# Five tiles of x brought in feature-major, their token scales spread by three products of diagonals

## The diff under test

For tiles 9, 11, 13, 14 and 15 the host supplies a second copy of x, feature-major, in float32. It is loaded into one of two pages and multiplied by the gain on GpSimd. The token-major tile is still loaded, for its mean square alone. The token's scale is written as a sum of three bfloat16 parts, each put on a diagonal; three TensorE products of a matrix of ones with these diagonals give the scales of all tokens in each partition, and one VectorE multiplication writes h. The two pages come from those that held the first gb and u weights, the mask's temporary moves to the last page of the layer norm's output, the layer norm of a tile is issued in the next tile's turn, and its variance is one VectorE operation instead of two. x tiles are requested earlier.

```diff
--- before.py
+++ after.py
@@ -132,6 +132,7 @@
 NTB = 4
 NPG = 25
 EPS = 1e-6
+FM_TILES = (9, 11, 13, 14, 15)
 POOL_WINDOWS = (2, 4, 8, 16)
 C_XA, C_GA, C_U, C_V, C_GB, C_Q, C_GC = 0, 1024, 2048, 3072, 4096, 5120, 6144
 PG_B = 8192
...
@@ -183,7 +186,8 @@
     ident = sb("ident", [128, 128], BF16)
     ones_bf = sb("ones_bf", [128, 128], BF16)
     oss = sb("oss", [128, 8], BF16)
-    small = sb("small_c", [128, 112], F32)
+    small = sb("small_c", [128, 128], F32)
+    rsplit = sb("rsplit", [128, 4], BF16)
     accl = sb("accl", [128, 1024], BF16)
     accl_s = [(accl[:, i * 512:(i + 1) * 512], Buf("accl%d" % i)) for i in range(2)]
     jk = sb("jk", [128, 512], BF16)
@@ -193,7 +197,7 @@
     ps = es.enter_context(nc.psum_tensor("ps", [128, 8, 512], F32))
     memf = mem[:].bitcast(F32)
     lng, lnb = small[:, 0:8], small[:, 8:16]
-    gbr, pscale, cinv = small[:, 16:40], small[:, 40:48], small[:, 48:112]
+    gbr, pscale, cinv, gpre = small[:, 16:40], small[:, 40:48], small[:, 48:112], small[:, 112:128]
 
     def vb(off, n):
         return mem[:, off // 2:off // 2 + n]
@@ -501,6 +505,61 @@
         both = vb(p * PG_B, 8192).rearrange("p (k t) -> p k t", k=16)
         nt_dma(i, both[:, :, (i % 4) * 128:(i % 4 + 1) * 128], hT_b[i])
 
+    fm_p, fm_b = {}, {}
+    dg_b = [accl_s[0][1], accl_s[1][1]]
+
+    def fm_load(i):
+        n = FM_TILES.index(i)
+        s = n % 2
+        if n < 2:
+            fm_p[s] = dyn()
+            fm_b[s] = nbuf("xf%d" % s, fm_p[s])
+        xf, g = page_f(fm_p[s]), gpre.rearrange("p (k t) -> p k t", t=1).to_broadcast([128, 16, 128])
+        dma_sp(xf, xf_d[n * 128:(n + 1) * 128, :], writes=[fm_b[s]], sem="d_xf%d" % s)
+        xv = xf.rearrange("p (k t) -> p k t", k=16)
+        for q in range(4):
+            r = slice(q * 4, q * 4 + 4)
+            P.op("pool", lambda e, r=r: e.tensor_tensor(out=xv[:, r], in0=xv[:, r], in1=g[:, r], op=ALU.mult),
+                 reads=[fm_b[s], small_b], writes=[fm_b[s]])
+
+    def fm_rstd(i):
+        z = FM_TILES.index(i) % 2
+        x_a(i, (1,))
+        stb = st_x[ST_SSX + i]
+        rstd_of(sc(ST_SSX + i), sc(ST_SSX + i), stb)
+        x_load(i + 4)
+        c = (ST_VM, ST_VM + 4)[z]
+        spb = Buf("rsp")
+        P.op("dve", lambda e: e.tensor_copy(out=sc(c), in_=sc(ST_SSX + i)), reads=[stb], writes=[spb])
+        for q in range(2):
+            P.op("dve", lambda e, q=q: e.tensor_copy(out=rsplit[:, 2 * z + q:2 * z + q + 1], in_=sc(c + q)),
+                 reads=[spb], writes=[spb])
+            P.op("dve", lambda e, q=q: e.tensor_scalar(out=sc(c + q + 1), in0=rsplit[:, 2 * z + q:2 * z + q + 1],
+                                                       scalar1=sc(c + q), scalar2=-1.0, op0=ALU.subtract,
+                                                       op1=ALU.mult), reads=[spb], writes=[spb])
+        for q in range(3):
+            P.op("dve", lambda e, q=q: e.tensor_scalar(out=accl[:, z * 512 + q * 128:z * 512 + q * 128 + 128],
+                                                       in0=ident[:], scalar1=sc(c + q), scalar2=None,
+                                                       op0=ALU.mult), reads=[spb, id_b], writes=[dg_b[z]])
+
+    def fm_norm(i):
+        n = FM_TILES.index(i)
+        s = n % 2
+        b = v_bank(i, 0)
+        fns = [mm(psb(b, 0, 128), ones_bf[:], accl[:, s * 512 + a * 128:s * 512 + a * 128 + 128], a == 0, a == 2)
+               for a in range(3)]
+        P.group("pe", fns, reads=[dg_b[s], stat_b], writes=[bank[b]])
+        xv = page_f(fm_p[s]).rearrange("p (k t) -> p k t", k=16)
+        rv = psb(b, 0, 128).rearrange("p (k t) -> p k t", k=1).to_broadcast([128, 16, 128])
+        both = vb(HT[i // 4][0] * PG_B, 8192).rearrange("p (k t) -> p k t", k=16)
+        dst = both[:, :, (i % 4) * 128:(i % 4 + 1) * 128]
+        P.op("dve", lambda e: e.tensor_tensor(out=dst, in0=xv, in1=rv, op=ALU.mult),
+             reads=[fm_b[s], bank[b]], writes=hT_b[i])
+        if n + 2 >= len(FM_TILES):
+            drop(fm_p[s])
+        else:
+            fm_load(FM_TILES[n + 2])
+
     def x_load(i, waits=()):
         if i < NTT:
             nt_load(i, xrows(i), waits=waits)
@@ -516,11 +575,12 @@
                                            accum_out=sc(ST_VS + tt)), reads=bks, writes=[stb, junk_b])
         P.op("act", lambda e: e.activation(out=junk, in_=pv, func=AF.Square, scale=1.0 / 32,
                                            accum_out=sc(ST_VQ + tt)), reads=bks, writes=[stb, junk_b])
-        P.op("dve", lambda e: e.tensor_tensor(out=sc(ST_VT + tt), in0=sc(ST_VS + tt), in1=sc(ST_VS + tt),
-                                              op=ALU.mult), reads=[stb], writes=[stb])
-        P.op("dve", lambda e: e.tensor_tensor(out=sc(ST_VR + tt), in0=sc(ST_VQ + tt), in1=sc(ST_VT + tt),
-                                              op=ALU.subtract), reads=[stb], writes=[stb])
-        rstd_of(sc(ST_VR + tt), sc(ST_VR + tt), stb)
+        P.op("dve", lambda e: e.tensor_scalar(out=sc(ST_VR + tt), in0=sc(ST_VS + tt), scalar1=sc(ST_VS + tt),
+                                              scalar2=sc(ST_VQ + tt), op0=ALU.mult, op1=ALU.subtract),
+             reads=[stb], writes=[stb])
+        P.op("act", lambda e: e.activation(out=sc(ST_VR + tt), in_=sc(ST_VR + tt), func=AF.Sqrt, scale=-1.0,
+                                           bias=sc(ST_EPS)), reads=[stb], writes=[stb])
+        P.op("dve", lambda e: e.reciprocal(out=sc(ST_VR + tt), in_=sc(ST_VR + tt)), reads=[stb], writes=[stb])
         P.op("dve", lambda e: e.tensor_scalar(out=vn_v(tt), in0=pv, scalar1=sc(ST_VS + tt),
                                               scalar2=sc(ST_VR + tt), op0=ALU.add, op1=ALU.mult),
              reads=bks + [stb], writes=[vn_b[tt]])
@@ -608,7 +668,7 @@
         v_bn(tt, 0)
     drop(*VN, dyn=False)
     take(*VN)
-    vn_b += [nbuf("vn%d" % tt, VN[tt // 4]) for tt in range(NTT)]
+    vn_b += [nbuf("vn%d" % tt, VN[tt // 4]) for tt in range(12)]
     for part in range(2):
         for tt in range(3):
             v_mm(tt, 1, 0, part)
@@ -634,7 +694,7 @@
     wt = {}
 
     def sgu_load():
-        p = dyn()
+        p = VN[3]
         wt["p"] = p
         wt["b"] = [nbuf("wtmp", p), nbuf("triu", p)]
         dma_sp(vf(p * PG_B, 1024), sgu_wt_d, writes=[wt["b"][0]], sem="d_m0")
@@ -648,7 +708,9 @@
         P.op("dve", lambda e: e.tensor_tensor(out=wsT, in0=wtmp,
                                               in1=triu.rearrange("p (h t) -> p h t", h=1).to_broadcast([128, 8, 128]),
                                               op=ALU.mult), reads=wt["b"], writes=[wsT_b])
-        drop(p)
+        drop(p, dyn=False)
+        take(p)
+        vn_b.extend([nbuf("vn%d" % tt, p) for tt in range(12, NTT)])
 
     def sgu_bias(half, b):
         fns = [mm(psb(b, q * 128, (q + 1) * 128), ones_bf[:], wsT[:, half * 4 + q, :], True, True)
@@ -660,40 +722,49 @@
                 out=tsg[:, h, :], in0=psb(b, q * 128, (q + 1) * 128), scalar=lnb[:, h:h + 1], in1=tsg[:, h, :],
                 op0=ALU.mult, op1=ALU.add), reads=[bank[b], tsg_b, small_b], writes=[tsg_b])
 
+    x_load(8)
+    x_load(9)
     for tt in range(4, NTT):
         v_mm(tt, 0, 0)
+        if tt + 1 in FM_TILES:
+            fm_norm(tt + 1)
+        if tt > 4:
+            v_ln(tt - 1)
         v_mm(tt, 0, 1)
         if tt == 4:
             v_mm(tt, 1, 0)
-        if tt + 1 < NTT:
+        if tt + 1 < NTT and tt + 1 not in FM_TILES:
             x_pe(tt + 1)
         if tt == 4:
             x_a(6, (2,))
+            x_load(10)
+            fm_load(FM_TILES[0])
             v_bn(3, 1)
             v_bn_end(3)
+        elif tt + 2 in FM_TILES:
+            fm_rstd(tt + 2)
         elif tt + 2 <= NTT:
             x_a(tt + 2)
+            x_load(tt + 6)
         if tt + 2 == NTT:
             x_dma(NTT)
         if tt > 4:
             v_mm(tt, 1, 0)
         v_mm(tt, 1, 1)
-        v_ln(tt)
-        if tt + 4 <= NTT:
-            x_load(tt + 4)
+        if tt == NTT - 1:
+            v_ln(tt)
+        if tt == 5:
+            sgu_load()
+            fm_load(FM_TILES[1])
+        if tt == 7:
+            sgu_mask()
+        if tt in (8, 9):
+            sgu_bias(tt - 8, v_bank(tt + 3, 1))
         if tt + 4 > NTT:
             drop(xt_p[tt % NX])
             if tt == NTT - 1:
                 drop(xt_p[0])
             pump(1, cap=8)
-        if tt == 5:
-            sgu_load()
-        if tt == 7:
-            sgu_mask()
-            pump(1, waits=[xt_b[3].wtok])
-            pump(1)
-        if tt in (8, 9):
-            sgu_bias(tt - 8, v_bank(tt + 3, 1))
     wdone(("v", 0, 0), ("v", 0, 1), ("v", 1, 0), ("v", 1, 1))
     drop(PS0, PS1, dyn=False)
     take(PS0, PS1)
@@ -1358,6 +1429,7 @@
     }
     cols = np.concatenate([f(sgu_ln_g)[0].reshape(8, 128).T, f(sgu_ln_b)[0].reshape(8, 128).T,
                            f(branch_norm)[0].reshape(24, 128).T, f(pool_scale)[0].reshape(8, 128).T], axis=1)
+    gcol = f(norm_pre)[0].reshape(16, 128).T
     in_maps = []
```

(7 more changed lines are left out.)

## The program it belongs to

```python
h = rmsnorm(x, norm_pre)                      # x: (4, 4096, 2048)
proj = h @ w_in                               # columns xa | ga | u | v | gb | q | gc, 1024 each
k_m, v_m = split(rmsnorm(mem, mem_norm) @ w_kv)
ya = pool_mixer(xa) * silu(ga)                # causal means over windows 2, 4, 8, 16
yb = u * (tril(W_s) layernorm(v) + b_s) * silu(gb)   # in chunks of 128 tokens, 8 heads
yc = memory_cross_attention(q, k_m, v_m) * silu(gc)
y = concat(rmsnorm(ya), rmsnorm(yb), rmsnorm(yc))
out = x + rmsnorm(y @ w_out, norm_post)
```

## The kernel as it stood

| | |
|---|---|
| median of 3 runs | 1243.49 us (1243.32 to 1243.79) |
| profiled execution | 1243.65 us, span 1241.8 us |
| TensorE busy | 1215.6 us, 98% of the span |
| VectorE, ScalarE, GpSimd busy | 493.4, 465.3, 216.2 us |
| chain that ended last | TensorE 93%, VectorE 2%, ScalarE 2% |
| v stage, transposes of tile 6 to the last v matmul | 68.8 to 149.2 us |
| granted TensorE clock, all cores | 0.998 to 0.999 |

### One profiled run, no edit

How to read it: one execution, slowest core, us unless ns; L and a number is a source line. 1 busy time by engine, 2 the same in 40 slices (tenths; PEclk the granted TensorE clock), 3 DMA queues, 4 the chain that set the end, 5 groups by cost and what they waited for, 6 DMA issues and landing times.

```text
span 1241.8 us, 17876 instructions; the slowest of 8 cores (1239.5 to 1241.8 us)
## 1 busy us (share of the span) xinstructions
PE 1215.6 (98%) x6248; PEld 583.4 (47%) x6248; DVE 493.4 (40%) x789; ACT 465.3 (37%) x863; POOL 216.2 (17%) x206
## 2 busy tenths in 40 slices
PE   5989999999999999999999999999999999999997
PEld 3445444444444455555554444444444444444444
DVE  5477533322323333444443233333332544343434
ACT  4277633422222223222225555555632232222222
POOL 1000001121121011211121101111232222222222
PEclk9999999999999999999999999999999999999999
DMA  9866512653325351645435541442695483544341
GB/s 217 223 184 166 101 56 69 117 96 63 63 60 85 77 103 44 106 85 93 93 65 102 85 85 31 78 89 68 164 208 137 163 278 90 156 149 114 90 115 68
DMA packets 50937, 137.82 MB, mean 111 GB/s; under 512 B 22785, under 2 KB 35201, under 8 KB 37137
## 3 DMA queue, kind: packets, MB, share of 16 engines
q0 software_dynamic: 7632, 50.86, 25.2%
q1 hardware_dynamic: 43218, 85.83, 23.2%
HBM read 153.39 MB, written 29.36 MB: 147 GB/s over the span
## 4 chain that ended last, share of the span: by engine, by line
PE 93%; DVE 2%; ACT 2%; issue 1%; DMA 1%; POOL 0%; DVEq 0%; SPq 0%; POOLq 0%; ACTq 0%
PE ps L280 92%; PE ps L283 1%; DMA mem_pages<-x 1%; DVE mem_pages L400 1%; ACT mem_pages L394 0%; ACT mem_pages L1068 0%; ACT L1068 0%; DVE stat L1063 0%; DVE stat L561 0%; ACT stat L257 0%; DVE mem_pages L1114 0%; DVE mem_pages L1206 0%; POOL mem_pages L751 0%; ACT L770 0%; POOL accl L751 0%
## 5 line engine op out<-in xcount | busy, mean ns | idle before, releaser
L280 PE MATMUL ps<-mem_pages 128*128 128x512 bf16 (+2 forms) x5784 | 1191.1, 368 | 3.3 <-ACT mem_pages L414 1.9
L280 PEld LDWEIGHTS ps<-mem_pages 128*128 128x128 bf16 x5784 | 557.4, 98 | 620.4 <-issue 11.8
L751 POOL TENSOR_TENSOR mem_pages<-mem_pages 128x512 f32<-128x512 f32 x72 | 91.2, 1266 | 599.4 <-ACT mem_pages L744 597.0
L738 ACT ACTIVATE mem_pages<-mem_pages,small_c 128x512 bf16<-128x512 f32 x96 | 68.8, 716 | 275.8 <-DVE mem_pages L810 148.5
L1175 DVE SCALAR_TENSOR_TENSOR mem_pages<-ps,stat,mem_pages 128x512 f32<-128x512 f32 (+1 forms) x130 | 96.5, 743 | 160.8 <-PE ps L280 134.0
L1183 POOL TENSOR_TENSOR mem_pages<-mem_pages 128x512 f32<-128x512 f32 (+1 forms) x65 | 81.3, 1251 | 250.0 <-ACT jk L1179 250.0
L1179 ACT ACTIVATE jk<-mem_pages 128x512 bf16<-128x512 f32 (+1 forms) x65 | 40.5, 623 | 215.1 <-DVE mem_pages L1175 215.1
L941 DVE TENSOR_TENSOR mem_pages<-mem_pages 128x526 f32<-128x526 f32 (+3 forms) x80 | 56.1, 702 | 101.1 <-ACT mem_pages L935 96.1
L800 DVE TENSOR_TENSOR mem_pages<-ps,mem_pages 128x512 f32<-128x512 f32 x32 | 22.1, 691 | 141.0 <-PE ps L280 141.0
L786 DVE CAST mem_pages<-ps 128x512 bf16<-128x512 f32 (+1 forms) x24 | 14.4, 602 | 129.3 <-PE ps L280 126.1
L770 ACT ACTIVATE mem_pages<-ps 128x512 f32<-128x512 f32 x96 | 54.5, 591 | 22.1 <-PE ps L280 18.6
(11 more groups left out here) (65 smaller groups left out, 430.8 us busy)
## 6 DMA issues: line engine op xcount, KB each, us to landing
mem_pages<-w_pages POOLq DMA_DIRECT2D x44, 1024.0 KB, 14.2
mem_pages<-x SPq DMA_DIRECT2D x32, 1024.0 KB, 9.2
out<-mem_pages SPq DMA_DIRECT2D x15, 1024.0 KB, 6.2
y_scr<-mem_pages SPq DMA_DIRECT2D x96, 128.0 KB, 2.1
mem_pages<-y_scr SPq DMA_DIRECT2D x12, 1024.0 KB, 14.0
mem_pages<-w_pages POOLq DMA_DIRECT2D x8, 512.0 KB, 21.0
mem_pages<-mem SPq DMA_DIRECT2D x2, 1024.0 KB, 7.1
mem_pages<-mem_norm SPq DMA_DIRECT2D x1, 1024.0 KB
```

The source lines that it names most:

```text
L280: return lambda e: e.matmul(out, lhsT=lhsT, rhs=rhs, start=start, stop=stop)
L738: P.op("act", lambda e: e.activation(out=yv, in_=tmp, func=AF.Copy, scale=gbr[:, c:c + 1]), reads=[tmp_b[i], gbr_b], writes=[ring_b[r]])
L751: P.op("pool", lambda e: e.tensor_tensor(out=accl_v if last else acc, in0=acc, in1=dst, op=ALU.add), reads=[dst_b, acc_b[tb]], writes=[acc ...
```

## Expected

TensorE was taken to bound the v stage; 4.0 us saved against 3.1 us of new waits and 2 us of late u weights gave +1 us, 1244.5 us, no change. Range 1240 to 1249 us.

## Measured

The kernel needs nearly the same time, 0.44% more.

The changed kernel takes 1249.13 us (median of five executions, 1248.77 to 1250.19) against 1243.7 us: ratio 1.0044, 95% interval 1.0030 to 1.0058. The profiled execution took 1249.13 us; its slowest core spanned 1246.8 us, 5.0 us more than before.

What follows compares the result with a forecast made beforehand.

Steps and rivals of the forecast that it cites:

- the new waits of TensorE: V stage: waits of 0.85 us before tiles 14 and 15, 0.6 before 11 and 12, 0.1 elsewhere; 3.1 us in all.
- -4.0 + 3.1 + 2: Whole kernel: time freed on TensorE and by the shorter variance, plus new waits, plus late u weights; +1 us.
- the late weights: After the v stage: gb lands just in time, u about 2 us late, one load taking 10.6 us to land.
- what is freed: Five tiles of the v stage: three products replace sixteen transposes, 0.72 us a tile, 3.6 us in all on the path.
- the waits for the diagonals: Tiles 13, 14, 15: square, one-column operations and diagonals run in series behind the previous normalization, 7.9 us against 7.1 of matmuls.
- a delay for the weight loads: GpSimd's queue: the first gb and u loads stand behind the gain products of tile 15, four times 1.27 us.
- if the small waits do not come about, 1240 us: Whole kernel, low end of the range: without the small TensorE waits it takes 1240 us; faster had chance 0.25.
- The one-step variance: Chain feeding the early transposes, where TensorE idled 1.4 us: one VectorE operation less, about 0.4 us gained.

## Review

### Why the prediction was wrong

The forecast was 1244.5 us, no change, between 1240 and 1249 us. Measured were 1249.13 us, 0.44% slower. The step that failed is the sum's term for the new waits of TensorE, 3.1 us, which came to 8.4 us. In the forecast's own terms, -4.0 + 3.1 + 2 became -3.6 for the transposes, +0.4 for tile 7 (where 0.4 us were to be gained), +8.4 for the waits and 0 for the late weights: +5.2 of the 5.4 us that the stage grew.

**Main cause: the token scales come later than TensorE needs them.** In the five tiles TensorE's work shrinks to 7.07 us a tile, and the products that replace the transposes need a scale that ScalarE and VectorE make in series, behind the normalization of the tile before. The five groups of products start 7.8 us late in sum, where 3.6 us were freed. With three later loads left out and the first weights loaded earlier, so that in the trace no core waited for a transfer, the kernel took 1248.1 us with the whole chain and 1240.0 to 1240.5 us with a scale of one part, one diagonal and one product. The split and the two further diagonals and products thus cost about 8 us, of which TensorE's own ten products are 0.55. The short chain without late transfers is about 4 us faster than the kernel before, but it leaves out three loads and two parts of the scale; no kernel with all the loads was that fast.

**Right: what is freed.** Sixteen transposes held TensorE 0.89 us, three products hold it 0.17 us, and the difference in five tiles is 3.6 us on the path.

**Right in kind, wrong in size: the waits for the diagonals.** The forecast named this series of steps and gave all the new waits 3.1 us; they came to 8.4 us, and to 8.8 with the longer wait of tile 7. It put waits of 0.1, 0.6, 0.1, 0.85 and 0.85 us before the five groups; measured were 1.71, 1.46, 0.84, 2.26 and 1.50 us. Before tile 12 it put 0.6 us, and 0.59 were measured. Two things made the five too small. The first is the steps themselves: from one group to the next it counted 7.9 us, and with GpSimd's gain products left out it was 8.49 us. The five one-column operations start 0.25 to 0.32 us apart and the diagonals 0.33 us, so that from the first of the five to the end of the last diagonal it is 2.4 us, where the forecast had about 2. For single tiles, where a layer norm and the copies of transposes stand in front, it added too little. The second is GpSimd, below. With GpSimd's gain products left out, the five waits were still 6.0 us against a forecast of 2.5.

**Missing: GpSimd beside VectorE.** The forecast used the gain products only as a delay for the weight loads. But three diagonals that take 0.98 us alone took 1.74 us when gain products ran, up to 2.66 us on other cores of the same execution and up to 3.15 us with the scale issued first, and a normalization took 2.95 in place of 2.35 us. Without the gain products every set took 0.98 us, the five groups came 1.8 us and tile 7 0.6 us less late, and the kernel took 1247.3 us: some 2 us are theirs. The Trainium skill, page "SBUF — State Buffer", section "SBUF: two separate sides", states that VectorE and GpSimd share one pair of ports as a lock, for VectorE's 2-port modes and, against a GpSimd operation that reads SBUF, for VectorE operations with two SBUF inputs. The trace agrees for the normalizations: the one with two SBUF inputs was stretched, and the one that reads its scale from PSUM took 2.27 to 2.29 us with gain products beside it and without. The diagonal has one SBUF input and would be of the first kind; no row shows its mode, and that the operations are blocked rather than slowed the rows do not show.

**Wrong for this kernel, but a real mechanism: the late u weights.** The forecast gave them 2 us. In the changed kernel TensorE did not wait for them: the stage, which the forecast read as ending at 149.2 us before the change, ended there at 152.65, and the waits for the diagonals made it 5 us longer still. When the products no longer waited, with constant diagonals, the weights were 2.4 us late on one core of a pair (they took 17.7 us to land, where the forecast used 10.6), the granted clock was 0.61 and 0.54 in two stretches of 2 us behind it, and the kernel took 1249.6 us: the slowest core had gained nothing. When the weights were then loaded earlier with a short chain, the last feature-major tile was late instead, by up to 5.95 us. So the two delays do not add; the longer hides the other. This is why taking out the main cause alone does not bring the time back.

**Wrong: "if the small waits do not come about, 1240 us".** That number was met only when the waits and the late transfers were both gone.

**Order does not help.** With the scale issued ahead of the layer norm the diagonals were in time, but the layer norm and the copies were late, and the kernel took 1249.2 us.

**The one-step variance** puts one operation of 0.27 us in place of two of 0.15 and 0.16 us. Tile 7's transposes, where 0.4 us was to be gained, came 0.45 us later than before, with gain products beside their normalization; with the gain products left out they came 0.15 us sooner than before. Alone it was not tried.

**Half clock is not the cause in the profiled execution.** In this stage one core alone shows it, behind a wait of 3.0 us: its next 32 matmuls took 1.69 us longer, but the next group of products came only 0.2 us later than on a core at full clock, which waits for its diagonals instead. The slowest core shows none. What it cost in the executions that were not profiled is open.

### What to carry to other kernels

When work is taken off the engine that bounds a stage, the time per tile gets shorter for all the others: lay out the chain that feeds the next tile in series, with the start-to-start distance of small operations and not their duration, and compare it with the new, shorter time per tile. A wait that an experiment removes may have hidden a second one; look at the cores one by one, since the slowest sets the time, and remove both before the first is acquitted. Before work is given to an idle GpSimd, see what VectorE does in the same microseconds.

### What the runs showed of the hardware

- Behind some waits of TensorE of 2.0 to 6 us, in these kernels, the granted clock was at its lower level for 3 to 6 us of the work that followed, behind others not: behind 3.0 us, 32 matmuls took 8.76 us in place of 7.07, and behind 2.9 us on another core of the same execution they took 7.07. With the first weights loaded earlier, 32 matmuls took 8.76 us behind a wait of 1.99 us; with constant diagonals the clock stayed at 1.00 behind one of 2.60 us.
- Beside GpSimd's products, VectorE's normalization with two SBUF inputs took up to 3.21 us in place of 2.35 in the changed kernel; the one with one input in SBUF and one in PSUM took 2.27 to 2.29 us on all cores, beside them or not.
- One load of 1 MB lands in 7.8 us on one core and in 15.2 us on another in the same execution, at the same stage. In the kernels with a short chain or constant diagonals one core of each pair (0 and 1, 2 and 3, ...) was late and its neighbour less or not at all. The Trainium skill, page "HBM Reference", section "Specifications (TRN2)", states that two cores share the bandwidth of one memory domain. The pattern agrees; that the neighbour's traffic is the cause was not tried.
